# Gate and up products of the second feed-forward network by a seven-product block scheme

## The diff under test

In iterations 3 to 9 of the second network, the gate and up products of the first three of the four K-tile groups are computed together. A group is a 2 x 2 block product: two token halves of 128 by two K halves of 256, times two K halves by {gate, up} of 512 columns. In place of eight block products it takes seven, of six matmuls each, of which four use sums or differences of weight blocks and four of activation blocks. GpSimd makes the four weight sums of each group (USUM, five buffers) from RAW, and once, before the loop, the activation sums (ASUM), whose high and low parts stay in SBUF. Each of the seven weight blocks is split by ScalarE and VectorE as before. The results are put together by VectorE after the third group. The fourth group and the down products stay as they were. GpSimd also makes four of the twelve low parts of those slices. The ring gets a fourth WHI and WLO buffer. The iterations are written out in place of a loop, and the transposes of the hidden product go in two halves.

```diff
+NS = 3
+SEVEN_FIRST, SEVEN_LAST = 3, NF - 1
+N_SEVEN = SEVEN_LAST - SEVEN_FIRST
+PER_SEVEN = 24 + 3 * NS
+GATE_END = 7 * NS + 2 * (4 - NS)
+UP_END = GATE_END + 2 * (4 - NS)
+POOL_LOW = (GATE_END - 1, UP_END - 1, UP_END + 1, UP_END + 3)
...
+            def seven_source(turn, q, e):
+                unit = U_SEVEN + 12 * turn + 2 * q
+                g, u = RAW[unit % 4], RAW[(unit + 1) % 4]
+                return (g[:, 0:2, :], g[:, 2:4, :], u[:, 2:4, :])[e] if e < 3 else USUM[(4 * (NS * turn + q) + e - 3) % 5]
...
# GpSimd
+            def column_sums(turn, q):
+                unit, first = U_SEVEN + 12 * turn + 2 * q, 4 * (NS * turn + q)
+                g, u = RAW[unit % 4], RAW[(unit + 1) % 4]
+                of = lambda n: USUM[(first + n) % 5]
...
+                landed_unit(pool, unit)
+                landed_unit(pool, unit + 1)
+                place_free(0)
+                pool.tensor_tensor(of(0), g[:, 0:2, :], u[:, 0:2, :], ALU.add).then_inc(u_done, 1)
+                place_free(1)
+                pool.wait_ge(u_done, first + 1)
+                pool.tensor_tensor(of(1), of(0), u[:, 2:4, :], ALU.add).then_inc(u_done, 1)
+                place_free(2)
+                pool.tensor_tensor(of(2), u[:, 0:2, :], u[:, 2:4, :], ALU.add).then_inc(u_done, 1)
+                place_free(3)
+                pool.wait_ge(u_done, first + 2)
+                pool.tensor_tensor(of(3), of(1), g[:, 2:4, :], ALU.add).then_inc(u_done, 1)
+            def low_here(sub, unit, half):
+                j, _ = ring(sub)
+                pool.wait_ge(hi_done, sub + 1 - native_before(sub))
+                pool.tensor_tensor(WLO[j][:, :, :], RAW[unit % 4][:, 2 * half:2 * half + 2, :],
+                                   WHI[j][:, :, :].bitcast(F32), ALU.subtract).then_inc(lo_pool, 1)
...
+            for turn in range(N_SEVEN):
+                for q in range(NS):
+                    column_sums(turn, q)
+                for at in POOL_LOW:
+                    unit, half = divmod(at - 7 * NS, 2)
+                    low_here(SUB_SEVEN + PER_SEVEN * turn + at, U_SEVEN + 12 * turn + 2 * NS + unit, half)
...
# VectorE
+                def low(src):
+                    j, _ = ring(c.sub.at)
+                    if not on_pool(c.sub.at):
+                        dve.wait_ge(hi_done, c.sub.value(1) - native_before(c.sub.at))
+                        nc.vector.tensor_tensor(WLO[j][:, :, :], src, WHI[j][:, :, :].bitcast(F32), ALU.subtract)\
+                            .then_inc(lo_done, 1)
+                    c.sub.at += 1
...
# TensorE
+                def piece(out_, high, low, first, last):
+                    j, _ = ring(c.sub.at)
+                    low_ready()
+                    for k in range(2):
+                        mm(out_, high(k), WHI[j][:, k, :], first and k == 0)
+                        mm(out_, low(k), WHI[j][:, k, :], False)
+                        ins = mm(out_, high(k), WLO[j][:, k, :], False, last and k == 1)
+                    ins.then_inc(pe_sub, 1)
+                    c.sub.at += 1
...
+                        piece(bank("A", 0), *plain(4 * q, 0), first, last)
+                        piece(bank("A", 1), *plain(4 * q + 2, 0), first, False)
...
+                        piece(bank("B", 0), *mixed(3), first, False)
+                        piece(bank("B", 1), *mixed(0), first, last)
...
+                        piece(bank("C", 0), *mixed(1), first, last)
...
+                        piece(bank("C", 1), *mixed(2), first, last)
...
+                        piece(bank("D", 0), *plain(4 * q + 2, 1), first, False)
```

More of the change, by code:

```diff
@@ L113, with on_pool, pool_lows, dve_lows @@
 DOWN_LAST = [(0, 0), (0, 1), (1, 0), (1, 1), (0, 2), (1, 2), (0, 3), (1, 3)]
-RING3 = ((2 * U_FFN1, 2 * U_WIN2 + 30), (2 * U_WOUT2 + 8, 2 * N_UNITS))
+RING3 = ((2 * U_FFN1, 2 * U_WIN2 + 30), (2 * U_WOUT2 + 8, 2 * U_FFN2 + 64))
+NS = 3
+SEVEN_FIRST, SEVEN_LAST = 3, NF - 1
+N_SEVEN = SEVEN_LAST - SEVEN_FIRST
+U_SEVEN = U_FFN2 + 8 + 12 * 2
+SUB_SEVEN = 2 * U_SEVEN
+PER_SEVEN = 24 + 3 * NS
+GATE_END = 7 * NS + 2 * (4 - NS)
+UP_END = GATE_END + 2 * (4 - NS)
+U_AFTER, SUB_AFTER = U_SEVEN + 12 * N_SEVEN, SUB_SEVEN + PER_SEVEN * N_SEVEN
+N_SUBS = 2 * N_UNITS + 3 * NS * N_SEVEN
+POOL_LOW = (GATE_END - 1, UP_END - 1, UP_END + 1, UP_END + 3)
+def on_pool(s):
+    return SUB_SEVEN <= s < SUB_AFTER and (s - SUB_SEVEN) % PER_SEVEN in POOL_LOW
+def pool_lows(s):
+    return sum(on_pool(n) for n in range(SUB_SEVEN, s))
+def dve_lows(s):
+    return s - native_before(s) - pool_lows(s)
+def unit_end(unit):
+    if unit < U_SEVEN:
+        return 2 * unit + 2
+    if unit >= U_AFTER:
+        return SUB_AFTER + 2 * (unit - U_AFTER) + 2
+    turn, at = divmod(unit - U_SEVEN, 12)
+    first = SUB_SEVEN + PER_SEVEN * turn
+    if at < 2 * NS:
+        return first + at // 2 * 7 + 2 + at % 2
+    return first + 7 * NS + 2 * (at - 2 * NS) + 2
+def sums_of(unit):
+    turn, at = divmod(unit - U_SEVEN, 12)
+    if not 0 <= turn < N_SEVEN or at >= 2 * NS:
+        return 0
+    return 4 * (turn * NS + at // 2) + 4 - at % 2
+def place_of(s):
+    if s < SUB_SEVEN:
+        return (s - RING3[1][0]) % 3
+    return (s - SUB_SEVEN) % 4 if s < SUB_AFTER else (s - SUB_AFTER) % 3
 def ring(s):
@@ L123, in ring @@
         return s % 2, s
+    if s >= SUB_SEVEN:
+        before = [n for n in range(max(s - 8, RING3[1][0]), s) if place_of(n) == place_of(s)]
+        return place_of(s), s - before[-1] if before else 0
     for first, last in RING3:
@@ L163, in __init__ @@
         self.quad, self.chain = Count(), Count()
+        self.low = Count()
         self.all = dict(unit=self.unit, sub=self.sub, A=self.A, B=self.B, C=self.C, ada=self.ada,
-                        ada_group=self.ada_group, gate=self.gate, hid=self.hid, quad=self.quad, chain=self.chain)
+                        ada_group=self.ada_group, gate=self.gate, hid=self.hid, quad=self.quad, chain=self.chain,
+                        low=self.low)
     def enter(self, turn, **per):
@@ L212, in build @@
         WLO2 = place("WLO2", [P, 2, COLS], F32R)
+        here[0] = arena + 4 * T * 64
+        WHI3 = place("WHI3", [P, 2, COLS], F32R)
+        WLO3 = place("WLO3", [P, 2, COLS], F32R)
+        AHI, ALO = [], []
+        for n, at in enumerate((32, 48, 56)):
+            here[0] = arena + 4 * T * at
+            AHI.append(place(f"AHI{n}", [P, 4, 2, P], F32R))
+            ALO.append(place(f"ALO{n}", [P, 4, 2, P], F32R))
         here[0] = end
@@ L225, in build @@
         WLO = [place(f"WLO{i}", [P, 2, COLS], F32R) for i in range(2)]
-        WHI.append(WHI2)
-        WLO.append(WLO2)
+        WHI += [WHI2, WHI3]
+        WLO += [WLO2, WLO3]
         PRM = place("PRM", [P, BLOCKS * P])
@@ L281, in build @@
         chunk = lambda t, n: t[:, :, n * 512:(n + 1) * 512]
+        USUM = [tiles(n, 4).rearrange("p (a b) -> p a b", a=2) for n in (24, 28, 72, 76, 80)]
+        HSUM = tiles(40, 4).rearrange("p (a b) -> p a b", a=4)
+        ASUM = [tiles(n, 4).rearrange("p (m a b) -> p m a b", m=4, a=2) for n in (24, 28)]
+        Q1_COPY, X_SUM, WY_SUM = tiles(44, 2), tiles(46, 2), tiles(40, 4)
+        bank = lambda pair, n: PAIR[pair][:, n, :]
         row = lambda t, n: t[:, n * 512:(n + 1) * 512].rearrange("p (a b) -> p a b", a=1).to_broadcast([P, 2, 512])
@@ L293, in build @@
         pe_tb = sem("pe_tb")
+        lo_pool, u_done = sem("lo_pool"), sem("u_done")
+        a_sum, a_hi, a_lo = sem("a_sum"), sem("a_hi"), sem("a_lo")
+        q1_copied, seven_ev = sem("q1_copied"), sem("seven_ev")
+        half_t, half_hi, half_lo = sem("half_t"), sem("half_hi"), sem("half_lo")
         free = {p: sem(f"free_{p}") for p in "ABC"}
@@ L354, in slot_free @@
                     sp.wait_ge(pe_sub, last + 2)
+                elif c.unit.at - 4 >= U_SEVEN:
+                    end = unit_end(c.unit.at - 4)
+                    sp.wait_ge(lo_done, dve_lows(end))
+                    if pool_lows(end):
+                        sp.wait_ge(lo_pool, pool_lows(end))
+                    if sums_of(c.unit.at - 4):
+                        sp.wait_ge(u_done, sums_of(c.unit.at - 4))
                 elif last >= 0:
@@ L378, in row_from_dram, with ffn_by_sevens @@
                 sp.dma_start(GT_ROW, row_dram[k:k + 1, :].to_broadcast([P, D])).then_inc(gt_row, 16)
+            def ffn_by_sevens(k, wg, wu, ucol, wd, gate_up, down):
+                gate_up(0)
+                gate_up(1)
+                down(0)
+                gate_up(2)
+                down(1)
+                for i in range(SEVEN_FIRST, SEVEN_LAST):
+                    for q in range(NS):
+                        load(wg, 4 * q, i * COLS)
+                        load(wu, 4 * q, ucol + i * COLS)
+                    for q in range(NS, 4):
+                        load(wg, 4 * q, i * COLS)
+                    for q in range(NS, 4):
+                        load(wu, 4 * q, ucol + i * COLS)
+                    for n in range(4):
+                        load(wd, (i - 1) * 4, n * COLS)
```

(281 more changed lines are left out.)

29 lines of the change are left out of this document (25 added, 4 removed).

## The program it belongs to

```python
h2 = _rms(x, g_norm2) * (1 + sc2) + sh2                    # 256 x 2048
gate, up = jnp.split(h2 @ w_ffn_in, 2, axis=-1)            # 2 x 5632 columns
x = x + gt2 * ((jax.nn.silu(gate) * up) @ w_ffn_out)       # 5632 -> 2048
```

## Baseline

| what | value |
|---|---|
| time, median of three runs | 2519.57 us (2518.47 to 2519.95) |
| span of the profiled execution | 2517.7 us |
| PE (TensorE matmul) busy | 2440.5 us, 97% |
| DVE (VectorE) busy | 1793.1 us, 71% |
| ACT (ScalarE) busy | 1082.6 us, 43% |
| POOL (GpSimd) busy | 223.2 us, 9% |
| chain of work that ended last | PE 86%, DVE 5%, DMA 4%, ACT 4% |
| granted TensorE clock from the fifth of 40 slices on | 9 (90% or more) |
| second network, stretch 2100 to 2250 us: DMA | 189 GB/s, share 0.57 |

### Profiler output for the unedited kernel

The page is one execution under the profiler, slowest core; times in us unless marked ns, Lnnn a source line. Parts: engine busy times, 40 slices in busy tenths (PEclk is TensorE's granted clock), DMA queues, the critical chain, the costliest instruction groups (busy, mean ns, idle before and its releaser), DMA issues.

```text
span 2517.7 us, 30560 instructions
## 1 busy us (share of the span) xinstructions
PE 2440.5 (97%) x11620; PEld 2000.9 (79%) x11620; DVE 1793.1 (71%) x1751; ACT 1082.6 (43%) x1243; POOL 223.2 (9%) x397
## 2 busy tenths in 40 slices
PE   4899999999999999999999999999999999999999
PEld 3679448888888888879997778788788888888887
DVE  6878887888888888778785445865688555555565
ACT  2035124444444444464346557644544444444443
POOL 4412210111111111001110000000011000000000
PEclk8899999999999999999999999999999999999999
DMA  9999996898889888647985555355588555555654
GB/s 367 382 337 354 403 358 225 308 328 313 312 321 328 317 318 323 209 152 279 341 291 162 166 172 161 117 184 200 198 320 285 191 192 185 197 184 192 208 184 150
DMA packets 291262, 643.01 MB, mean 255 GB/s; under 512 B 21883, under 2 KB 34749, under 8 KB 290269
## 3 DMA queue, kind: packets, MB, share of 16 engines
q1 hardware_dynamic: 234512, 436.45, 50.8%
q0 software_dynamic: 56096, 205.02, 21.8%
q10 hardware_dynamic: 556, 0.18, 0.0%
HBM read 639.47 MB, written 2.13 MB: 255 GB/s over the span
## 4 chain that ended last, share of the span: by engine, by line
PE 86%; DVE 5%; DMA 4%; ACT 4%; issue 1%; POOL 0%; DVEq 0%; ACTq 0%; POOLq 0%
PE PS L1783 84%; DMA R<-in_w_ada 3%; DVE R L1093 2%; ACT WHI L580 1%; DVE WLO L1073 1%; DMA RAW<-in_w_ffn_gate 1%; PE PS L2013 1%; PE PS L1907 1%; PE PS L1938 0%; DVE H L1243 0%; ACT R L658 0%; ACT L945 0%; ACT L588 0%; DVE H L1242 0%; ACT L937 0%
## 5 line engine op out<-in xcount | busy, mean ns | idle before, releaser
L1073 DVE TENSOR_TENSOR WLO<-RAW,WHI 128x1024 fp32r<-128x1024 f32 x760 | 929.7, 1225 | 610.3 <-ACT WHI L580 608.0
L580 ACT ACTIVATE WHI<-RAW 128x1024 fp32r<-128x1024 f32 x760 | 805.5, 1061 | 1118.3 <-PE PS L1783 1103.0
L1783 PE MATMUL PS<-WHI,H 128*128 128x512 f32 x4064 | 1263.1, 392 | 5.7 <-DVE WLO L1073 5.0
L1783 PEld LDWEIGHTS PS<-WHI,H 128*128 128x128 f32 x4064 | 755.0, 188 | 173.8 <-DVE WLO L1073 16.0
L1783 PE MATMUL PS<-WLO,H 128*128 128x512 f32 x2032 | 792.1, 390 | 0.0
L1783 PEld LDWEIGHTS PS<-WLO,H 128*128 128x128 f32 x2032 | 381.4, 188 | 80.8
L1093 DVE SCALAR_TENSOR_TENSOR R<-R,CA 128x1024 f32<-128x1024 f32 x326 | 417.6, 1281 | 36.7 <-DMA R<-in_w_ada 29.7
L1783 PE MATMUL PS<-WHI,HID 128*128 128x512 f32 x1280 | 395.2, 390 | 0.0
L514 POOL DMA_DIRECT2D R<-in_w_ada x284 | 150.9, 531 | 1586.7 <-DVE R L1090 555.1
L1783 PEld LDWEIGHTS PS<-WHI,HID 128*128 128x128 f32 x1280 | 239.3, 188 | 49.0
L1783 PE MATMUL PS<-WLO,HID 128*128 128x512 f32 x640 | 249.1, 389 | 0.0
(11 more groups left out here) (233 smaller groups left out, 1233.7 us busy)
## 6 DMA issues: line engine op xcount, KB each, us to landing
R<-in_w_ada POOLq DMA_DIRECT2D x348, 512.0 KB, 6.7
RAW<-in_w_in SPq DMA_DIRECT2D x88, 1024.0 KB, 5.6
RAW<-in_w_ffn_in SPq DMA_DIRECT2D x88, 1024.0 KB, 5.0
RAW<-in_w_ffn_gate SPq DMA_DIRECT2D x44, 1024.0 KB, 6.9
RAW<-in_w_ffn_up SPq DMA_DIRECT2D x44, 1024.0 KB, 5.3
RAW<-in_w_ffn_down SPq DMA_DIRECT2D x44, 1024.0 KB, 8.3
RAW<-in_w_ffn_out SPq DMA_DIRECT2D x44, 1024.0 KB, 5.0
RAW<-in_w_out SPq DMA_DIRECT2D x32, 1024.0 KB, 7.3
```

What stands on the lines that cost most here:

```text
L580: nc.scalar.activation(WHI[j][:, :, :], RAW[slot][:, 2 * half:2 * half + 2, :], ACT.Copy)\
L1073: nc.vector.tensor_tensor(WLO[j][:, :, :], RAW[slot][:, 2 * half:2 * half + 2, :], WHI[j][:, :, :].bitcast(F32), ALU.subtract).then_inc(lo ...
L1783: return nc.tensor.matmul(o, a, b, start=start, stop=stop, skip_group_check=True)
```

## Expected

TensorE was taken as the bound, with 126 fewer matmuls. Seven iterations, each 66.2 us cut to 62.1 plus 1.5 of waits, save about 18 us, less about 1 at the ends: 2503 us, range 2488 to 2575.

## Timing with the edit

Slower: a run takes 3.0% more time than it did.

The changed kernel takes 2595.18 us (median of four runs, 2593.42 to 2599.36) against 2519.57 us before: a ratio of 1.0302, 95% interval 1.0287 to 1.0316. It is 75.6 us slower.

What follows compares the result with a forecast made beforehand.

Steps and rivals of the forecast that it cites:

- TensorE's saving: In the seven rewritten iterations, 126 fewer matmuls drop 28.7 us, so an iteration would need about 62 us.
- The 1.5 us of waits: In each rewritten iteration's short products, 1.5 us allowed for waits because VectorE just runs level.
- VectorE runs just level in the short products: In 21 short products, 28.7 us in all, VectorE has 25.7 us of low parts and about 4 us other work.
- Each engine's work must fit in 62 us: Per iteration, added work fits in 62 us: ScalarE splits 35 us, VectorE 49 us, GpSimd 14 to 44 us.
- The price guessed for a GpSimd operation: For each of 16 sums and low parts an iteration, 0.9 us (one pass) to 2.7 us (three passes).
- The rival, taking turns,: GpSimd and VectorE, both reading two SBUF operands, alternate: 71.6 us an iteration, kernel near 2560 us; slower given 0.40.
- The cost at the ends: Around the seven rewritten iterations, about 1 us of the saving was expected to be lost.

## Review

### Why the prediction was wrong

The prediction was 2503 us, faster; the kernel took 2595.18 us, 75.6 us more than before.

**The main cause.** The four weight sums per K-tile group on GpSimd and the low parts on VectorE (the subtraction that leaves the low half of a rounded weight slice) both read two operands from SBUF, and while one runs the other stands still. In the changed kernel a low part beside a sum takes up to 3.4 us in place of 1.23, and where the two follow each other without a break they advance by one pair every 3.32 us, while the short products (six matmuls each) need a low part every 1.37 us. That makes an iteration 75.66 us in place of 66.18. With the sums cut to 16 columns and everything else kept, the kernel took 2503.86 us; with the sums replaced by GpSimd memsets of about the same length, 2504.00 us. So about 91 us come from the sums' reading and adding, not from the number of instructions and not from how long GpSimd is busy. With 84 sums of the same size, for which nothing waits, added to the old kernel, it took 2548.48 us in place of 2519.57.

**TensorE's saving: right.** The forecast was 126 matmuls fewer and an iteration of about 62 us where TensorE is the bound. With the sums cut short an iteration took 62.16 us, seven times 4.02 or 28.1 us less than before. The 1.5 us of waits that were allowed for each iteration did not come.

**VectorE runs just level in the short products: right, but only while GpSimd does not read.** The forecast was that VectorE keeps up with one low part every 1.37 us. With the sums cut short TensorE was busy for the whole of an iteration. The margin was the weak place: 21 low parts in 28.7 us left about nothing for a longer one. The tightest stretch of the iteration is the one in which the sums run.

**Each engine's work must fit in 62 us: this step failed.** It added up each engine by itself, VectorE 49 us and GpSimd 14 to 44 us, and took both as free of each other. Measured in one iteration of the changed kernel, VectorE's busy time was 68.7 us and GpSimd's 48.3; with the sums cut short VectorE's was 47.8. The difference is waiting for the other engine, which the profile counts as busy. The price guessed for a GpSimd operation, 0.9 to 2.7 us, does hold the 2.40 us measured of one alone; the price of one in company was missing.

**The rival, taking turns, was the right mechanism, priced too low and held for the less likely.** It gave 71.6 us an iteration and 2560 us, from the sum of VectorE's low parts and GpSimd's operations over the whole iteration, against 75.66 us measured. Part of what it lacked is the price of a GpSimd operation: with the 2.40 us measured in place of its 2.25, the same sum gives 74.0 us. It also spreads the meetings evenly. In fact they fall in the first part: the chain stays on VectorE for 45.5 us there, and about 29 us follow with TensorE as the bound, which give nothing back. The Trainium skill, "SBUF — State Buffer", section "Who interferes with whom", states that a VectorE instruction with two SBUF inputs contends with a GpSimd instruction that reads SBUF, not with one that only writes it. The traces agree: a low part takes up to 3.4 us beside a sum and 1.22 us beside memsets. The same page of the Trainium skill, section "Summary: rules for kernel authors", states that the second one to issue blocks until the first has ended. The traces agree here too: a low part that starts beside a running sum ends 1.1 us after the sum, about the 1.23 us that it takes alone. Had the chances gone by that rule, slower would have been the likelier side.

**The cost at the ends: too small.** About 1 us was allowed. With the sums cut short, seven iterations saved 28.1 us but the kernel only 15.8, so about 12 us are lost around them. Visible are a product about 5 us later (1899.01 in place of 1893.89) after the activation sums, which GpSimd makes by the same kind of instruction beside low parts, and a first wait of 4.8 us of TensorE for VectorE. Right after this wait TensorE's clock was at the lower of its two levels (start and end of the stretch, its length, busy us of PE, PEld, DVE, ACT and POOL, granted clock, DMA share, GB/s):

```profile
1971.34:1976.59 5.25, 5.25 (x12) 4.11 (x13) 4.46 (x4) 1.06 (x1) 0.25 (x1) 0.50 0.97 357
```

The granted clock was 0.50 (1.2 GHz) and 12 matmuls took 5.25 us; at the 0.228 us a matmul of the old kernel they would take 2.7, so about 2.5 us went there. The three add up to the 12 us, but none of them was tried alone. That the prediction's 2503 us equals the time with short sums is thus in part two errors that cancel, 1.5 us an iteration and the ends.

### What to carry to other kernels

Before work goes to GpSimd as a spare engine, look at what VectorE does at the same moment: if both have two SBUF operands, add their times as if they were one engine's, stretch by stretch and not over the whole iteration. Whether a GpSimd operation with a single SBUF operand costs as much was not run. The idle shares of the two engines do not show any of this: in the kernel before, GpSimd was busy for 9% of the span and VectorE for 71%. In a trace the sign is an instruction of unchanged shape whose mean time grows (1.23 to 2.10 us here) while its neighbours with a PSUM operand stay as they were.

### What the runs showed of the hardware that was not expected

The taking of turns is strict and even: while both engines have work ready, one low part and one sum alternate, 3.32 us a pair, about 1.1 and 2.2 us. With the sums added to the old kernel, 12 of them and 12 low parts went on so for 39.2 us, and neither engine overtook the other. So the shorter operation pays most: a low part grows by a factor of up to 2.8 (1.23 to 3.4), a sum by 1.4 (2.40 to 3.36). GpSimd memsets of 0.96 us each, writing the same buffers beside the same low parts, cost VectorE nothing that could be measured (1.22 us a low part). VectorE operations of the same size with one operand in PSUM kept their 1.21 us beside the sums.
